# Order of work in the gated delta mixer of a two-layer encoder: level products before turns, later decay builds, output gate of the first head group earlier

**Trace summary.** How to read it: one execution, slowest core, us unless ns; L and a number is a source line. 1 busy time by engine, 2 the same in 40 slices (tenths; PEclk the granted TensorE clock), 3 DMA queues, 4 the chain that set the end, 5 groups by cost and what they waited for, 6 DMA issues and landing times.

```text
span 1847.0 us, 20493 instructions
## 1 busy us (share of the span) xinstructions
PE 1665.2 (90%) x8667; PEld 791.4 (43%) x8667; DVE 578.0 (31%) x1026; ACT 499.5 (27%) x1011; POOL 63.5 (3%) x83
## 2 busy tenths in 40 slices
PE   7899799898899979999998789889799988999888
PEld 4464344242243324444444578754443332433233
DVE  3562411020210113289941365452311111102033
ACT  3232211110011015456621566433111010111043
POOL 2000000000000000000001432000000000000000
PEclk9999899999999999999999799899899999999999
DMA  7200569999999992012120000262399999999941
GB/s 247 84 7 40 228 289 428 427 428 428 427 424 427 429 415 101 1 54 83 51 86 0 2 2 2 93 260 104 134 427 428 429 427 428 423 428 428 427 160 46
DMA packets 50330, 450.29 MB, mean 244 GB/s; under 512 B 4867, under 2 KB 7135, under 8 KB 25535
## 3 DMA queue, kind: packets, MB, share of 16 engines
q1 hardware_dynamic: 49712, 448.67, 58.6%
q0 software_dynamic: 288, 0.22, 0.0%
q10 hardware_dynamic: 239, 0.09, 0.0%
HBM read 446.87 MB, written 2.10 MB: 243 GB/s over the span
## 4 chain that ended last, share of the span: by engine, by line
PE 69%; DMA 21%; DVE 4%; ACT 4%; issue 1%; POOL 0%; DVEq 0%; ACTq 0%; POOLq 0%
PE banks L1069 29%; PE banks L1531 21%; DMA ring<-in_moe_w_up 8%; DMA ring<-in_moe_w_down 7%; DMA ring<-in_moe_w_gate 6%; PE banks L1230 4%; PE banks L1518 3%; PE banks L1557 2%; PE banks L1585 2%; PE banks L1239 1%; PE banks L1281 1%; PE banks L1150 1%; PE banks L1259 1%; PE banks L1051 1%; ACT xn L659 1%
## 5 line engine op out<-in xcount | busy, mean ns | idle before, releaser
L1531 PE MATMUL banks<-ring,misc 128*64 128x512 f32 x2048 | 462.3, 601 | 46.8 <-DMA ring<-in_moe_w_up 24.6
L1531 PEld LDWEIGHTS banks<-ring,misc 128*64 128x64 f32 x2048 | 147.0, 138 | 336.8 <-issue 280.2
L1531 PE MATMUL banks<-ring,hid_t 128*64 128x512 f32 x1024 | 229.7, 596 | 25.9 <-DMA ring<-in_moe_w_down 23.0
L1069 PE MATMUL banks<-ring,xt 128*128 128x512 f32 (+1 forms) x576 | 244.9, 587 | 0.9 <-ACT xt L706 0.5
L2129 DVE TENSOR_TENSOR work<-work,banks 128x512 f32<-128x512 f32 x32 | 33.5, 1046 | 493.4 <-PE banks L1531 493.4
L1069 PE MATMUL banks<-xt,ring 128*128 128x512 f32 x384 | 168.0, 593 | 0.0
L1021 ACT ACTIVATE misc<-banks 32x512 f32<-32x512 f32 x64 | 37.6, 587 | 477.6 <-PE banks L1531 477.3
L1069 PEld LDWEIGHTS banks<-ring,xt 128*128 128x128 f32 x576 | 109.1, 190 | 134.3 <-issue 133.2
L1531 PEld LDWEIGHTS banks<-ring,hid_t 128*64 128x64 f32 x1024 | 71.8, 137 | 174.8 <-issue 145.7
L2144 DVE COPY misc<-banks 32x512 f32<-32x512 f32 x64 | 44.2, 691 | 238.5 <-PE banks L1531 238.1
L1069 PEld LDWEIGHTS banks<-xt,ring 128*128 128x128 f32 x384 | 72.7, 190 | 90.9 <-issue 90.9
(11 more groups left out here) (274 smaller groups left out, 1535.9 us busy)
## 6 DMA issues: line engine op xcount, KB each, us to landing
ring<-in_moe_w_gate SPq DMA_DIRECT2D x64, 2048.0 KB, 24.7
ring<-in_moe_w_up SPq DMA_DIRECT2D x64, 2048.0 KB, 24.7
ring<-in_moe_w_down SPq DMA_DIRECT2D x64, 2048.0 KB, 25.6
ring<-in_gdn_w_in SPq DMA_DIRECT2D x8, 2048.0 KB, 8.5
ring<-in_ple_w_gate SPq DMA_DIRECT2D x4, 2048.0 KB, 26.5
ring<-in_mla_w_out SPq DMA_DIRECT2D x2, 2048.0 KB, 23.2
ring<-in_ple_w_proj SPq DMA_DIRECT2D x2, 1024.0 KB, 28.5
xt<-in_gdn_w_out SPq DMA_DIRECT2D x1, 2048.0 KB, 7.9
```

Of the source, the lines that this page charges most:

```text
L1069: mm = pe.matmul(psum[:, banks.bank(st, i), 0:cols], lhs(k), rhs(k), start=(k == 0), stop=(k == n - 1))
L1531: mm = pe.matmul(psum[64 * f:64 * f + 64, bank, :], tokens(4 * kh + k), w[:, k, f * HALF:(f + 1) * HALF], start=(kh == 0 and k == 0), stop ...
```

**Old kernel.**

| what | value |
|---|---|
| median of 3 runs | 1847.97 us (1845.87 to 1848.78) |
| profiled execution | 1848.78 us |
| its span | 1847.0 us, 20493 instructions |
| mean granted TensorE clock | 0.971 |
| TensorE (PE) busy | 1665.2 us (90%) |
| VectorE (DVE) busy | 578.0 us (31%) |
| ScalarE (ACT) busy | 499.5 us (27%) |
| GpSimd (POOL) busy | 63.5 us (3%) |
| the stretch from 1050 to 1100 us | PE 42.90 us busy, DVE 27.19, ACT 34.32, POOL 16.07; clock 0.93 |
| the stretch from 1150 to 1200 us | PE 42.05 us busy, DVE 21.38, ACT 25.71; clock 0.84 |

**Reference program.**

```python
def chunk_gated_delta(q, k, v, beta, g):
    B, S, H, DK = q.shape
    DV = v.shape[-1]
    C = GDN_CHUNK
    N = S // C

    def to_chunks(t):
        return t.reshape(B, N, C, H, t.shape[-1]).transpose(0, 3, 1, 2, 4)

    q, k, v = to_chunks(q), to_chunks(k), to_chunks(v)
    beta = beta.reshape(B, N, C, H).transpose(0, 3, 1, 2)
    g = g.reshape(B, N, C, H).transpose(0, 3, 1, 2)
    gc = jnp.cumsum(g, axis=-1)
    idx = jnp.arange(C)
    incl = idx[:, None] >= idx[None, :]
    strict = idx[:, None] > idx[None, :]
    diff = gc[..., :, None] - gc[..., None, :]
    decay = jnp.where(incl, jnp.exp(jnp.where(incl, diff, 0.0)), 0.0)
    kb = k * beta[..., None]
    vb = v * beta[..., None]
    L = jnp.where(strict, jnp.einsum('bhncd,bhnsd->bhncs', kb, k) * decay, 0.0)
    eye = jnp.eye(C, dtype=jnp.float32)
    T = lax.linalg.triangular_solve(eye + L, jnp.broadcast_to(eye, L.shape), left_side=True, lower=True)
    u = T @ vb
    w = T @ (kb * jnp.exp(gc)[..., None])
    a_intra = jnp.einsum('bhncd,bhnsd->bhncs', q, k) * decay
    q_g = q * jnp.exp(gc)[..., None]
    k_g = k * jnp.exp(gc[..., -1:] - gc)[..., None]
    g_last = jnp.exp(gc[..., -1])
    xs = (jnp.moveaxis(u, 2, 0), jnp.moveaxis(w, 2, 0), jnp.moveaxis(a_intra, 2, 0),
          jnp.moveaxis(q_g, 2, 0), jnp.moveaxis(k_g, 2, 0), jnp.moveaxis(g_last, 2, 0))

    def step(state, inp):
        u_n, w_n, a_n, qg_n, kg_n, gl_n = inp
        v_new = u_n - w_n @ state
        o_n = qg_n @ state + a_n @ v_new
        state = state * gl_n[..., None, None] + jnp.swapaxes(kg_n, -1, -2) @ v_new
        return state, o_n

    state0 = jnp.zeros((B, H, DK, DV), jnp.float32)
    _, o = lax.scan(step, state0, xs)
    return o.transpose(1, 0, 3, 2, 4).reshape(B, S, H, DV)

def gdn_mixer(h, w_in, conv_w, A_log, dt_bias, norm_g, w_out):
    B, S, _ = h.shape
    H = GDN_HEADS
    proj = h @ w_in
    qkv = proj[..., :GDN_QKV_DIM]
    z = proj[..., GDN_QKV_DIM:GDN_QKV_DIM + H * GDN_DV]
    b = proj[..., GDN_QKV_DIM + H * GDN_DV:GDN_QKV_DIM + H * GDN_DV + 2 * H]
    a = proj[..., GDN_QKV_DIM + H * GDN_DV + 2 * H:]
    qkv = jax.nn.silu(centred_short_conv(qkv, conv_w))
    q = l2norm(qkv[..., :H * GDN_DK].reshape(B, S, H, GDN_DK)) * (GDN_DK ** -0.5)
    k = l2norm(qkv[..., H * GDN_DK:2 * H * GDN_DK].reshape(B, S, H, GDN_DK))
    v = qkv[..., 2 * H * GDN_DK:].reshape(B, S, H, GDN_DV).astype(jnp.float32)
    beta = jax.nn.sigmoid(b.astype(jnp.float32)).reshape(B, S, 2, H)
    g = -jnp.exp(A_log.astype(jnp.float32)) * jax.nn.softplus(
        a.astype(jnp.float32).reshape(B, S, 2, H) + dt_bias.astype(jnp.float32))
    o_fwd = chunk_gated_delta(q, k, v, beta[:, :, 0], g[:, :, 0])
    o_bwd = jnp.flip(chunk_gated_delta(jnp.flip(q, 1), jnp.flip(k, 1), jnp.flip(v, 1),
                                       jnp.flip(beta[:, :, 1], 1), jnp.flip(g[:, :, 1], 1)), 1)
    o = (o_fwd + o_bwd).astype(h.dtype)
    o = rmsnorm(o, norm_g) * jax.nn.silu(z.reshape(B, S, H, GDN_DV))
    return o.reshape(B, S, H * GDN_DV) @ w_out

...

def encoder_trunk(x, p, W):
    h = x
    for i in range(DEPTH):
        hn = rmsnorm(h, W['norm_mix_g'][i])
        j = i // N_MIXERS
        if i % N_MIXERS == 0:
            h = h + mla_mixer(hn, W['mla_w_in'][j], W['mla_q_norm_g'][j], W['mla_w_qb'][j],
                              W['mla_kv_norm_g'][j], W['mla_w_kvb'][j], W['mla_w_out'][j])
        else:
            h = h + gdn_mixer(hn, W['gdn_w_in'][j], W['gdn_conv_w'][j], W['gdn_A_log'][j],
                              W['gdn_dt_bias'][j], W['gdn_norm_g'][j], W['gdn_w_out'][j])
        h = h + expert_choice_moe(rmsnorm(h, W['norm_ffn_g'][i]), W['moe_w_router'][i],
                                  W['moe_w_gate'][i], W['moe_w_up'][i], W['moe_w_down'][i])
        gate = jax.nn.sigmoid(rmsnorm(h, W['norm_ple_g'][i]) @ W['ple_w_gate'][i])
        h = h + (p[i] @ W['ple_w_proj'][i]) * gate
    return rmsnorm(h, W['final_norm_g'])
```

**Patch.** Four things change; the arithmetic stays.

- In each level, the product z is issued before the turn ut on TensorE (their PSUM banks are claimed in that order too), and the wait for the transposed inverse moves to z, which is now first.
- In passes 1 and 2, the decay and key products of the next pass, numbers 2 and 3, are issued later: number 2 behind the level product d of v = 3, number 3 behind the attention products. ScalarE's exponentials and VectorE's products follow.
- The squares, roots and gates of head group 0 move to the end of pass 3. Before, the squares were spread over the fifth pass, and the roots and the gates stood behind it.
- The squares' unused element output goes to another scratch tile.

```diff
--- before.py
+++ after.py
@@ -295,7 +295,7 @@
 
             for q in range(QS):
                 for v in range(1, LEVELS):
-                    for name in ("ut", "z", "d"):
+                    for name in ("z", "ut", "d"):
                         level_banks.add(core[name], 4 * q + v - 1)
                 for a in range(4):
                     build_banks.add(core["decay"], 4 * q + a)
@@ -883,7 +883,7 @@
                         act.wait_ge(o_sq, 16 * f + 4 * a)
                     for g in range(4):
                         c = 4 * f + g
-                        act.activation(c_mc[:, 4 * g:4 * g + 4, :].rearrange("p u w -> p (u w)"), o_acc[:, j, c, :], ACT.Square,
+                        act.activation(c_z5[:, 4 * g:4 * g + 4, :].rearrange("p u w -> p (u w)"), o_acc[:, j, c, :], ACT.Square,
                                        scale=float(P ** -0.5), accum_out=fac[:, F_X, j, c:c + 1]).then_inc(o_sq, 1)
 
                 def root_out(f, a):
@@ -904,8 +904,6 @@
                         spread_u(p, 0)
                     if p:
                         keep(apply_banks, "z5", prev, c_z5, 32)
-                        if p == QS:
-                            square_out(0, 0)
                     else:
                         exp_decay(1, 0)
                     if p:
@@ -916,9 +914,6 @@
                         spread_u(p, 1)
                     if p:
                         keep(apply_banks, "z6", prev, c_z6, 64)
-                        if p == QS:
-                            square_out(0, 1)
-                            square_out(0, 2)
                     else:
                         exp_decay(1, 2)
                     if p >= 2 and p % 2 == 0:
@@ -935,7 +930,6 @@
                             keep(apply_banks, "vn", 4 * prev + a, c_vn[:, 4 * a:4 * a + 4, :], P)
                     if p in (1, 2):
                         exp_decay(p + 1, 1)
-                        exp_decay(p + 1, 2)
                     if p and m_prev == 0:
                         for a in (2, 3):
                             keep(apply_banks, "vn", 4 * prev + a, c_vn[:, 4 * a:4 * a + 4, :], P)
@@ -943,16 +937,20 @@
                         for a in range(4):
                             keep(apply_banks, "vn", 4 * prev + a, c_vn[:, 4 * a:4 * a + 4, :], P)
                     if p in (1, 2):
-                        exp_decay(p + 1, 3)
+                        exp_decay(p + 1, 2)
                     if live:
                         spread_u(p, 3)
+                    if p in (1, 2):
+                        exp_decay(p + 1, 3)
                     if p + 1 < QS:
                         start_level(p + 1)
                     if live:
                         end_levels(p)
-                square_out(0, 3)
-                for a in range(4):
-                    root_out(0, a)
+                    if p == QS - 1:
+                        for a in range(4):
+                            square_out(0, a)
+                        for a in range(4):
+                            root_out(0, a)
                 for a in range(4):
                     square_out(1, a)
                     root_out(1, a)
@@ -1250,6 +1248,7 @@
                 def level_z(q, v):
 
                     i, st = 4 * q + v - 1, core["z"]
+                    pe.wait_ge(t1_done, 5 * q + v)
                     if v == 1:
                         pe.wait_ge(m32_done, 4 * q + 4)
                     level_banks.claim(pe, st, i)
@@ -1262,7 +1261,6 @@
                 def level_turn(q, v):
 
                     i, st = 4 * q + v, core["ut"]
-                    pe.wait_ge(t1_done, 5 * q + v + 1)
                     level_banks.claim(pe, st, i)
                     for a in range(4):
                         mm = pe.transpose(psum[:, level_banks.bank(st, i), a * P:(a + 1) * P],
@@ -1389,8 +1387,8 @@
                     odd = prev % 2
                     build = p in (1, 2)
                     if live:
+                        level_z(p, 1)
                         level_turn(p, 0)
-                        level_z(p, 1)
                     if p:
                         z5(prev)
                     else:
@@ -1403,8 +1401,8 @@
                     else:
                         build_kk(1, 1)
                     if live:
+                        level_z(p, 2)
                         level_turn(p, 1)
-                        level_z(p, 2)
                     if p:
                         z6(prev)
                     else:
@@ -1424,8 +1422,8 @@
                     if build:
                         build_kk(p + 1, 0)
                     if live:
+                        level_z(p, 3)
                         level_turn(p, 2)
-                        level_z(p, 3)
                     if p and odd:
                         for a in range(4):
                             with_state("ks", prev, a)
@@ -1434,7 +1432,6 @@
                             new_values(prev, a)
                     if build:
                         build_kk(p + 1, 1)
-                        build_kk(p + 1, 2)
                     if live:
                         level_d(p, 3)
                     if p == QS:
@@ -1444,13 +1441,15 @@
                         for a in range(4) if odd else (2, 3):
                             new_values(prev, a)
                     if build:
-                        build_kk(p + 1, 3)
+                        build_kk(p + 1, 2)
                     if live:
+                        level_z(p, 4)
                         level_turn(p, 3)
-                        level_z(p, 4)
                     if p:
                         for a in range(4):
                             attend(prev, a)
+                    if build:
+                        build_kk(p + 1, 3)
                     if live:
                         level_d(p, 4)
                     if p + 1 < QS:
@@ -2011,26 +2010,28 @@
                             rhs(prev, a)
                     if build:
                         make_m(p + 1, 1)
-                        make_m(p + 1, 2)
                     if live:
                         merge(p, 3)
                     if p == QS:
                         for a in range(4):
                             add_qs(prev, a)
                     if build:
-                        make_m(p + 1, 3)
+                        make_m(p + 1, 2)
                     if live:
                         turn_z(p, 4)
                     if p:
                         for a in range(4):
                             add_av(prev, a)
+                    if build:
+                        make_m(p + 1, 3)
                     if live:
                         merge(p, 4)
                     if p + 1 < QS:
                         level_0(p + 1)
                         make_at(p + 1)
-                for a in range(4):
-                    gate_out(0, a)
+                    if p == QS - 1:
+                        for a in range(4):
+                            gate_out(0, a)
                 for a in range(4):
                     gate_out(1, a)
                 for k in range(1, KD, 2):
```

**Effect.** The kernel now needs 1.1% more time.

| | before | after |
|---|---|---|
| median | 1847.34 us (1845.87 to 1848.78, 4 runs) | 1868.47 us (1864.75 to 1869.37, 4 runs) |
| profiled execution, its span | 1848.78, 1847.0 us | 1865.09, 1863.4 us |
| mean granted clock of the profiled execution | 0.971 | 0.969 |

The ratio is 1.0109, with a 95% interval of 1.0094 to 1.0126: the changed kernel is 20 us slower, twice the forecast. The two profiled spans differ by 16.4 us only; the profiled execution after is among the kernel's fastest, the one before the slowest of its four.

The account below looks back on a forecast made before the run. The prediction took TensorE, busy most of the time, to be held by the level chain, its level product waiting for ScalarE's spreading copies. 7.8 + 2.4 + 0.0 = 10.2 us slower gave 1858 us, range 1849 to 1865.

Parts of the forecast that it names:

- the level term: Passes 0 to 3: z first delays turn and spreading copies by one z, stalling level products; about 7.8 us slower.
- VectorE's turn of z was never the last input: Levels of the four passes: VectorE's turn of z comes earlier, but was not what the level product waited for last.
- The later builds: After passes 1 and 2: the next pass's first inverse starts an estimated 1.2 us later each time; 2.4 us slower.
- they fill no stall: Decay and key products: moving them fills no stall, as TensorE did not wait there; no gain counted.
- The early gates: Fifth pass and mixer end: +6.9 us ahead of the first copy, -1.9 and -5.0 us behind; roughly cancels, 0.0 us.
- The third: Fifth pass: state copies no longer wait behind squares; 1.9 us saved.
- The rest: Behind the mixer: what follows shifts one to one, with no further term.
- The contrary case: Waits that come anyway absorb level stalls, squares hide in fifth-pass gaps; only 5.0 us saving remains: 1843 us; faster: chance 0.12.

**Why the direction was right and the size wrong.**

**The main cause.** In each level the product d needs two inputs: the turned inverse, spread by ScalarE in four copies of 2.39 us together, and z, turned by VectorE in 0.72 us. The copies are the longer branch. Issuing z first delays them by one z, about 1.0 us, and where TensorE has little else to do it stands still for that time. With the order of z and turn alone changed, the level products waited 12.1 us in all instead of 4.1, and the kernel took 1862.22 us instead of 1846.88, 15.3 of the 21.1 us by which the whole change raised the median. With two of the four copies left out (1.2 us), the same reordering cost 2.7 us, and none of it in the passes (144.4 us against 144.9). So the late start of the copies is the cause, and it is shown, not only argued.

**The step that failed: the level term, put at 7.8 us, measured 15.3 (11.5 to 17.5 by its interval).** The prediction summed the stalls, of 0.3 to 1.4 us each, that the late copies add ahead of the level products, and took this sum for the loss. It counted the stalls well. In the changed kernel the level products waited 13.2 us against 4.1, 9.1 more: 4.2, 1.7, 1.0 and 2.2 us in passes 0 to 3, where 3.2, 2.0, 1.0 and 1.6 were forecast. (That VectorE's turn of z was never the last input did not hold in one level: in level 4 of pass 0 the product waited 0.84 us for it before.) What it put at nothing is what follows a stall. TensorE ran many products after the longer pauses at the half clock (granted 0.5, which is 1.2 GHz in place of 2.4): the 32 matmuls of a level product took 1.94 us in place of 1.08, in level 3 of pass 0 right behind a pause of 2.52 us. In the profile with z first alone, TensorE's busy time in the passes rose by 12.5 us for the same work, the idle time by 5.5. The idle time rose by less than the 8.0 us of longer stalls because the wait for VectorE ahead of the query-key products at the end of pass 0 (1.9 us before) is gone and two like it are 0.2 us shorter each.

That profile is the slowest of four executions (1868.69 us), and so an upper end for the clock's share. In the profile of the whole change (1865.09 us) the passes grew by 12.3 us, of which 9.5 are idle time and 2.8 busy time; with the gates put back alone (1860.23 us) they also grew by 12.3, 8.8 idle and 3.5 busy. The later builds account for 1.9 of each. How the 15.3 us of the medians divide between stalls and clock was not measured; in these three executions the clock's part was 3 to 12 us.

The Trainium skill, page "TensorE: Matmul & The Clock Gate", section "What's actually happening", says that a gate sets the array's clock by how busy TensorE has lately been. By that rule a pause is paid for again in the products behind it, and the trace agrees: the granted clock was 0.94 in the passes before, 0.92 after, and 0.86 in the profiled execution with z first alone.

**What the profiles leave open.** The changed kernel's profiled span rose by 16.4 us and its median by 21.1, because the profiled execution before was 1.4 us above its median and the one after 3.4 us below. The four executions with z first alone took 1860.29, 1860.70, 1863.73 and 1868.69 us, at mean clocks of 0.968, 0.970, 0.967 and 0.963; with the later builds too, the spread was 8.1 us and the slower ones again had the lower clock. One stretch of 20 us ran at 0.66 with z first alone, where the changed kernel, with the same level order, held 1.00 over most of the same levels. The kernel before spread over 3.1 us in 19 executions. That the additional stalls make the time scatter is not shown, though: with z first and only two copies, where the level products waited 3.1 us in all, ten executions still spread over 7.6 us. Which stall will find which clock was not settled.

**The later builds, put at 2.4 us: right.** Alone they cost 2.6 us by the medians, about 2 by the ratio (0.2 to 3.9 by its interval), and 1.9 us in the passes of its trace. ScalarE's block copies wait for the last build and then hold the next pass's first inverse: in the changed kernel it starts 1.81 us behind the last transposition in place of 0.64, and in the run with the builds alone the same 1.2 us came up twice. That they fill no stall was right as well: a merge that came 1.75 us sooner was held again one level on.

**The early gates, put at 0.0 us: wrong as well, 4 to 5 us slower.** The forecast was 6.9 us for squares, table load and roots ahead of the fifth pass's first copy, less 1.9 and less 5.0. Two of the three terms held. The first copy of the fifth pass came 7.6 us later relative to the pass's first product (the 16 squares took 5.4 us where 4.7 was forecast: from the last square of a lane to the first of the next it is 0.48 us, not 0.29), and the last gate came 5.0 us sooner relative to the fifth pass's values, as forecast. The third, 1.9 us saved because state copies no longer stand behind squares, did not appear: those copies waited for TensorE, which ran the larger part of the state products at the half clock in either order (32 instructions in 5.87 us before, 5.73 after), and only 0.1 us was saved. And one was missing: TensorE's last 16 turns, which came behind 16 others after a pause of 1.52 us before, now come after one of 3.08 us and took 3.46 us in place of 1.97. 7.6 - 0.1 - 5.0 + 1.5 gives 4.0 us, where the traces show 3.9 and the run with the gates alone 3.9 by its ratio. ScalarE stood idle just before, waiting for the last inverse (4.9 us in the kernel before and with the gates alone, 3.8 in the changed one), and the squares need nothing of it; but they stand behind the copies that do. Whether they would hide there was not tried.

For the table load among these terms the Trainium skill, page "ScalarE: Activation LUTs", section "What ACT_TABLE_LOAD costs", gives 1283 ns and a drain of 1380 ns. The trace agrees with the load, 1.28 us, but not with a drain of that length beside it: the last square's read ends at 1204.15, the load runs from 1204.16, and the roots start at 1205.46. The measurement decides: 1.3 us in all.

**The rest followed.** What comes behind the mixer shifted one to one: its projection started 16.5 us later and the span grew by 16.4. The contrary case, that stalls are taken up by waits that come anyway, happened only for the 2.2 us ahead of the query-key products with z first alone, and not in the changed kernel (10.7 us there against 10.0 before).

**What to carry to other kernels.**

When two short products feed a third through different engines, issue first the one whose branch is longer behind TensorE (here 0.66 + 2.39 us against 1.08 + 0.72), not the longer product. When an estimate finds stalls in a TensorE stream that already drops to the half clock nearby, give the stalls a second term for the products behind them: here 8 to 9 us more of stalls came with 3 to 12 us more of busy time, so the range has to reach well above the sum of the stalls. Independent work placed behind the wait that makes a gap can't use the gap and delays whatever the gap's end releases; that it would hide ahead of the wait is plausible and was not tried.

**What the runs showed of the hardware that was not expected.**

The same 32 level matmuls take 1.08 us or 1.94 us by the granted clock. With stalls that were about 1.0 us longer each, the mean clock of the passes fell from 0.94 to 0.86 in one execution, and to 0.92 in that of the whole change. A pause of 11.4 us at the start of the fifth pass, by contrast, cost little beyond itself: TensorE ran at 0.5 behind it, but it had done so before as well, behind a pause of 3.8 us (mean clock from the last level to the projection 0.78 before, 0.77 with the early gates alone).
